# Own-token decay projections as split one-pass products, with the norm factor applied by VectorE

**Profiler page.** How to read it: one execution, slowest core, us unless ns; L and a number is a source line. 1 busy time by engine, 2 the same in 40 slices (tenths; PEclk the granted TensorE clock), 3 DMA queues, 4 the chain that set the end, 5 groups by cost and what they waited for, 6 DMA issues and landing times.

```text
span 862.3 us, 15086 instructions; the slowest of 8 cores (860.1 to 862.3 us)
## 1 busy us (share of the span) xinstructions
PE 843.4 (98%) x6348; PEld 801.8 (93%) x6348; DVE 411.2 (48%) x710; ACT 288.7 (33%) x475; POOL 16.4 (2%) x37
## 2 busy tenths in 40 slices
PE   5999999999999999999999999999999999999996
PEld 5888999989999899998999999999999998999995
DVE  4779751174411744117431777562525322465664
ACT  5672442235322153221522341051304333322333
POOL 0000000000000000000003000000000000000000
PEclk9999999999999999999999999899999999999998
DMA  8600321002210022100215865129897582999980
GB/s 249 191 35 0 107 90 50 1 2 93 104 50 1 1 99 98 50 1 1 106 42 166 271 216 190 50 81 288 252 291 245 188 245 58 311 341 340 336 276 25
DMA packets 19904, 119.38 MB, mean 138 GB/s; under 512 B 3674, under 2 KB 4314, under 8 KB 6398
## 3 DMA queue, kind: packets, MB, share of 16 engines
q1 hardware_dynamic: 18456, 115.76, 40.9%
q0 software_dynamic: 944, 2.13, 0.8%
q10 hardware_dynamic: 438, 0.53, 0.2%
HBM read 117.87 MB, written 0.52 MB: 137 GB/s over the span
## 4 chain that ended last, share of the span: by engine, by line
PE 90%; DVE 5%; ACT 2%; issue 2%; DMA 0%; DVEq 0%; ACTq 0%; POOL 0%
PE ps L498 84%; PE ps L591 4%; PE ps L596 2%; DVE wlo L1371 0%; ACT whi L922 0%; DMA hT<-in_key_mask 0%; DVE wlx L1371 0%; DVE kcv L1562 0%; DVE kcv L1564 0%; DVE grow L1497 0%; ACT grow L999 0%; ACT whx L922 0%; DVE kwn L1671 0%; DVE kpre L1544 0%; DVE gtmp L1397 0%
## 5 line engine op out<-in xcount | busy, mean ns | idle before, releaser
L498 PE MATMUL ps<-whi,zhi 128*128 128x256 f32 (+1 forms) x608 | 174.0, 286 | 0.0
L498 PE MATMUL ps<-wlo,zhi 128*128 128x256 f32 (+1 forms) x608 | 172.0, 283 | 0.0
L498 PE MATMUL ps<-whi,zlo 128*128 128x256 f32 (+1 forms) x608 | 172.0, 283 | 0.0
L498 PEld LDWEIGHTS ps<-wlo,zhi 128*128 128x128 f32 x608 | 116.6, 192 | 0.6 <-issue 0.2
L498 PEld LDWEIGHTS ps<-whi,zhi 128*128 128x128 f32 x608 | 116.6, 192 | 0.7 <-issue 0.2
L498 PEld LDWEIGHTS ps<-whi,zlo 128*128 128x128 f32 x608 | 116.6, 192 | 0.0
L1371 DVE TENSOR_TENSOR wlo<-raw,whi 128x1024 fp32r<-128x1024 f32 x40 | 48.6, 1224 | 137.0 <-ACT whi L922 136.8
L498 PE MATMUL ps<-zw,raw 128*128 128x130 f32 (+1 forms) x864 | 100.1, 275 | 0.0
L498 PEld LDWEIGHTS ps<-zw,raw 128*128 128x128 f32 x864 | 98.5, 191 | 0.3
L498 PE MATMUL ps<-zhi,whi 128*128 128x512 f32 x208 | 80.3, 392 | 0.0
L498 PE MATMUL ps<-zhi,wlo 128*128 128x512 f32 x208 | 79.7, 390 | 0.0
(11 more groups left out here) (373 smaller groups left out, 1290.3 us busy)
## 6 DMA issues: line engine op xcount, KB each, us to landing
raw<-in_w_UG SPq DMA_DIRECT2D x11, 1024.0 KB, 10.4
rawd<-in_w_DN SPq DMA_DIRECT2D x11, 1024.0 KB, 9.0
raw<-in_w_MG SPq DMA_DIRECT2D x6, 1024.0 KB, 5.9
raw_late<-in_w_UA SPq DMA_DIRECT2D x6, 1024.0 KB, 10.5
raw<-in_w_UA SPq DMA_DIRECT2D x5, 1024.0 KB, 10.5
xall<-in_x_all SPq DMA_DIRECT2D x8, 512.5 KB, 12.4
raw<-in_w_K SPq DMA_DIRECT2D x4, 1024.0 KB, 4.7
raw<-in_w_B SPq DMA_DIRECT2D x4, 1024.0 KB, 7.6
```

The lines of the kernel that those rows point to most:

```text
L498: return pe.matmul(o, l, r, start=start, stop=stop)
```

**Old kernel.**

| | us |
|---|---|
| median of 3 runs | 865.88 (865.74 to 867.11) |
| the profiled execution, its own time | 864.07 |
| its span on the slowest core (core 4) | 862.3 |
| spans of the other cores | 860.1 to 862.2 |
| PE busy | 843.4 |
| DVE busy | 411.2 |
| ACT busy | 288.7 |

**Task.**

```python
z = rmsnorm(x, norm_mix_g[l])
proj = z @ w_in[l]
...
f_fwd = lb[0] + (1.0 - lb[0]) * jax.nn.sigmoid(to_heads(hg_ff, HG_HEADS).astype(f32))
f_bwd = lb[1] + (1.0 - lb[1]) * jax.nn.sigmoid(to_heads(hg_fb, HG_HEADS).astype(f32))
o_fwd = hgrn2_scan(q_h, 1.0 - f_fwd, v_h, jnp.log(f_fwd))
o_bwd = flip(hgrn2_scan(flip(q_h), flip(1.0 - f_bwd), flip(v_h), flip(jnp.log(f_bwd))))
```

**Modification.**

`Bw` and `Fw` are computed from the split operands. PE multiplies each half panel's `whi` and `wlo` (stationary) with 130 columns of `zhi` and `zlo` (moving): 16 products of three one-pass matmuls, 48 records, where there were 16 fp32 products of two records, 32. The window needs token 0 behind token 1023, so `zhi`, `zlo` and `rs` get one more column, which DVE copies. As the split x lacks the token's factor, DVE multiplies PSUM with `rs` into a fp32 tile `ownf` (laid over the part of `Cst` that belongs to the last head), releases the PSUM pair and raises `own_raw`; ACT's sigmoids wait for `own_raw` and read `ownf`. The half panels of `F` stay in use until `Fw` instead of `S`, and SP no longer waits for `Bw` and `Fw` before it loads over a raw panel.

```diff
     if w in ("B", "F"):
-        return AT[("S", j)], h == 0
+        return AT[("S" if w == "B" else "Fw", j)], h == 0
...
+        ownf = Cst[:, ML_HEADS - 1, :, :, 0:WIN]
...
-            zhi = sb("zhi", [P, KT, SEQ], F32R, c)
-            zlo = sb("zlo", [P, KT, SEQ], F32R, c)
+            zhi = sb("zhi", [P, KT, SEQ + 1], F32R, c)
+            zlo = sb("zlo", [P, KT, SEQ + 1], F32R, c)
...
-                    if q[0] in ("B", "F") or (*q, 1) not in HALF_NO:
+                    if (*q, 1) not in HALF_NO:
                         sp.wait_ge(pe_done, LAST[q] + 1)
...
+            def own_decays(n, w, j):
+
+                for h in range(2):
+                    pe.wait_ge(lo_done, HALF_NO[(w, j, h)] + 1)
+                    hi, lo = [half_part(t, w, j, h) for t in (whi, wlo)]
+                    for c in range(2):
+                        o, cols = pair_of(n)[:, c * WIN:(c + 1) * WIN], slice(c * P, (c + 1) * P)
+                        for k in range(KT // 2):
+                            zh, zl = zhi[:, 4 * h + k, OTHER - 1:], zlo[:, 4 * h + k, OTHER - 1:]
+                            mm(o, hi[:, k, cols], zh, h == 0 and k == 0 and c == 0, False)
+                            mm(o, hi[:, k, cols], zl, False, False)
+                            ins = mm(o, lo[:, k, cols], zh, False, h == 1 and k == KT // 2 - 1 and c == 1)
+                    if h == 0 and w == "F":
+                        ins.then_inc(mid_step, 1)
+                return ins
...
                     pe.wait_ge(zw_done, 1)
-                    return window(n, (kind[0], j), zw[:, :, 1:1 + WIN], WIN)
+                    return own_decays(n, kind[0], j)
...
             def window_decays(n, kind, j):
 
-                done(n)
                 d = 0 if kind == "Bw" else 1
-                src = pair_of(n)[:, 0:2 * WIN].rearrange("p (c t) -> p c t", c=2)
+                src = ownf[:, d]
+                act.wait_ge(own_raw, 2 * j + d + 1)
...
-                line(TS(zw[:, :, 0:2], zw[:, :, 0:2], halo[:], None, ALU.mult))
+                line.free(TS(zw[:, :, 0:2], zw[:, :, 0:2], halo[:], None, ALU.mult))
+                for t in (zhi, zlo):
+                    line.free(dve.tensor_copy(t[:, :, SEQ], t[:, :, 0]))
+                line.free(dve.tensor_copy(rs[:, SEQ:], rs[:, 0:1]))
+                dve.wait_ge(dve_line, line.n)
...
+                elif kind in ("Bw", "Fw"):
+                    d = 0 if kind == "Bw" else 1
+                    done(n)
+                    line(TT(ownf[:, d], pair_of(n)[:, 0:2 * WIN].rearrange("p (c t) -> p c t", c=2),
+                            rs[:, OTHER - 1:].rearrange("p (o t) -> p o t", o=1).to_broadcast([P, 2, WIN]), ALU.mult))
+                    dve.sem_inc(f, 1)
+                    dve.sem_inc(own_raw, 1)
```

More of the change, by code:

```diff
@@ L268, in build @@
         wgr = view(Sst, 0, [P, KT], [1, P])
+        ownf = Cst[:, ML_HEADS - 1, :, :, 0:WIN]
         with ExitStack() as c:
-            zhi = sb("zhi", [P, KT, SEQ], F32R, c)
-            zlo = sb("zlo", [P, KT, SEQ], F32R, c)
+            zhi = sb("zhi", [P, KT, SEQ + 1], F32R, c)
+            zlo = sb("zlo", [P, KT, SEQ + 1], F32R, c)
             whi = sb("whi", [P, EARLY_SLOTS, D], F32R, c)
             wlo = sb("wlo", [P, EARLY_SLOTS, D], F32R, c)
-            rs = sb("rs", [P, SEQ], F32, c)
+            rs = sb("rs", [P, SEQ + 1], F32, c)
             mrow = sb("mrow", [ROWS, 4], F32, c)
@@ L409, in build @@
                              "p_done", "m_h", "m_sq")]
+        own_raw = sem("own_raw")
         y_m, y_h, mem_sq, mem_z, mem_hi, mem_lo, kx_done, vx_done, mg_done, x2_done, nsq, nrs, u_done = [
@@ L970, in window_decays @@
             def window_decays(n, kind, j):
-                done(n)
                 d = 0 if kind == "Bw" else 1
-                src = pair_of(n)[:, 0:2 * WIN].rearrange("p (c t) -> p c t", c=2)
+                src = ownf[:, d]
+                act.wait_ge(own_raw, 2 * j + d + 1)
                 line.free(A_(Fx[:, d, 2 * j:2 * j + 2], ends(src), ACT.Sigmoid))
-                A_(F[:, d, 2 * j * P:(2 * j + 2) * P].rearrange("p (c t) -> p c t", c=2), src[:, :, 1:1 + P], ACT.Sigmoid).then_inc(free[PAIR[n]], 1)
-                act.wait_ge(free[PAIR[n]], TURN[n] + 1)
+                line.free(A_(F[:, d, 2 * j * P:(2 * j + 2) * P].rearrange("p (c t) -> p c t", c=2), src[:, :, 1:1 + P], ACT.Sigmoid))
                 act.wait_ge(act_line, line.n)
@@ L1034, in _ @@
                 act.wait_ge(x_ld[k], 16)
-                A_(zhi[:, k], slab(k), ACT.Copy, scale=col[:, C_MIX + k:C_MIX + k + 1]).then_inc(z_hi, 1)
+                A_(zhi[:, k, 0:SEQ], slab(k), ACT.Copy, scale=col[:, C_MIX + k:C_MIX + k + 1]).then_inc(z_hi, 1)
                 if k >= SQUARES:
@@ L1458, in low @@
                 dve.wait_ge(z_hi, k + 1)
-                STT(zlo[:, k], xall[:, k, bass.ds(at(offset, 0), SEQ)], c_(C_MIX + k), zhi[:, k], ALU.mult, ALU.subtract).then_inc(z_lo, 1)
+                STT(zlo[:, k, 0:SEQ], xall[:, k, bass.ds(at(offset, 0), SEQ)], c_(C_MIX + k), zhi[:, k, 0:SEQ], ALU.mult, ALU.subtract).then_inc(z_lo, 1)
             def add_squares(k):
@@ L1496, in norms @@
                 dve.wait_ge(g_rows, 2)
-                line(TT(grow[:, :, 0:SEQ], grow[:, :, 0:SEQ], rs[0:ROWS].rearrange("p (o t) -> p o t", o=1).to_broadcast([ROWS, 2, SEQ]), ALU.mult))
+                line(TT(grow[:, :, 0:SEQ], grow[:, :, 0:SEQ], rs[0:ROWS, 0:SEQ].rearrange("p (o t) -> p o t", o=1).to_broadcast([ROWS, 2, SEQ]), ALU.mult))
                 dve.tensor_copy(grow[:, :, SEQ:], grow[:, :, 0:1]).then_inc(g_normed, 1)
```

**Effect.** The kernel now needs 1.5% more time.

| | before, us | changed, us |
|---|---|---|
| median of 4 runs each | 865.81 (864.08 to 867.11) | 878.64 (877.39 to 879.18) |
| the profiled execution, its own time | 864.07 | 878.22 |
| its span on the slowest core | 862.3 (core 4) | 876.4 (core 3) |

The changed kernel is slower: a ratio of 1.0147, with a 95% interval from 1.0126 to 1.0169, 12.8 us.

The account below looks back on a forecast made before the run. PE, busy for 98% of the span, was taken to bound the kernel. Steps in heads 1 to 3 (-2.07 us) and head 0 with a clock fall (+3.5) gave +1.4, 867.3 us; range 864.2 to 881.

Parts of the forecast that it names:

- the third rival: Own-token products on PE: weight load sets the pace, 115 ns each, +14.9 us, 880.8 us; chance 0.14.
- the forecast itself: Whole kernel: +1.4 us, 867.3 us, called no change leaning to slower; chance 0.60.
- The price of a one-pass product of 130 columns: PE's own-token steps: 67.2 ns a product, 0.34 us less a step, six steps in heads 1 to 3 save 2.07.
- Its argument against: Said against weight load setting the pace: narrow transposes need less for the same 128 columns of weights, 81 ns each.
- Head 0's loss: DVE and ACT chain ahead of `Kst`: ACT 1.8 us later, PE idles 3.1, loss 2.4, or 3.5 with the clock fall.
- The clock: Behind PE's 3.1 us idle in head 0 the clock falls, at least on the slowest core, costing 1.7 us.
- At nothing: Parts taken to cost 0: three column copies, DVE's product for `Bw` in heads 1 to 3, x rows of 1025 columns.
- The sum: Whole kernel: -2.07 us in heads 1 to 3 plus 3.5 in head 0, +1.4 in all.

Follow-up runs that it names:

- e5: Changed kernel with weights of 64 channels instead of 128 in each own-token product, the other 64 left out: 865.31 us, ratio 1.0004 to the kernel before.
- e8: Kernel before with only the new hand-over (DVE copies PSUM to the fp32 tile, ACT's sigmoids wait), fp32 products, rows of 1024: 868.57 us in its one run.
- e10: Changed kernel without the products of `whi` with `zlo`, 32 one-pass products a step instead of 48: 868.47 us, ratio 1.004 to the kernel before.
- e6: Kernel before with only the rows of the two split x tiles lengthened from 1024 to 1025 columns: 865.08 us, ratio 1.000.
- e9: Changed kernel with two matmuls a product instead of three, `whi` once with 260 moving columns, DVE adding the halves: 869.7 us, ratio 1.0057 to the kernel before.
- e1: Changed kernel with 66 moving columns instead of 130 in each own-token product: a step of 5.36 us, 112 ns a record; total not read, lower clock.
- e2: Changed kernel with 192 moving columns instead of 130 in each own-token product: a step of 5.42 us, 113 ns a record; total not read, lower clock.
- e7: Kernel before with only the rows of the two split x tiles lengthened from 1024 to 1028 columns: 865.65 us, ratio 1.0004.

**Why the prediction was wrong.**

The time lies in the stated range only because the range had been drawn up to the third rival; the forecast itself, 867.3 us and no change, did not come, and its mechanism failed in one step.

- **The price of a one-pass product of 130 columns** is that step. The forecast extended the line through 256 and 512 columns to 130 and took 67.2 ns; the product measured 112. The line is that of streaming, and e5 with 64 ns comes near it at 130 columns once the load is short. But with 128 columns of weights 66, 130 and 192 moving columns cost the same, so that the load of the next product, and not the streaming, sets the pace there. A step grew by 1.82 us in place of shrinking by 0.34. This is the third rival, with 112 ns in place of its 115, which had been given a chance of 0.14.
- Its argument against, that narrow transposes take 81 ns "for the same 128 columns of weights", did not hold: their weights have 2 rows where the products have 128, and why they are quicker was not tried. The rows that bore on it were the other one there, a fp32 record with one column at 115 ns, and the earlier trace rows, one with 130 columns at 111.6: a price that does not depend on the columns, as the runs then found for one pass. The Trainium skill (TensorE: Matmul & The Clock Gate, "LDWEIGHTS (loading the stationary operand)") puts a load at its number of columns over 1.2 ns, an estimate of 107 ns for 128 columns, and the runs come near it: 112 in sequence. Its 81 ns for each pair (same page, "Back-to-back issue gap") is not what these fp32r products showed, at 128 columns of weights or at 64.
- **Head 0's loss** was sized right and does not occur. ACT's decays are 1.75 us late in the changed kernel (1.8 forecast), and the hand-over alone costs 2.44 or 3.36 us (e8; 2.4 and 3.5 forecast). But in the changed kernel PE takes 3.64 us longer over `Bw` and `Fw` and is the last to arrive: from the start of `Bw` to the end of `Kst` it takes 26.95 us against 24.47, 2.5 more.
- **The clock** falls behind an idle of 3.0 us on all eight cores (e5), and behind one of 2.5 us on five of eight (e8). But it also falls on five of eight behind one of 1.9 us (e10), so the length of the idle alone, by which the forecast expected it, does not decide. A fall lengthened the two `Kst` by 1.3 to 1.6 us on most cores of e5 and by 2.8 on the slowest (1.7 forecast). In the changed kernel PE does not idle there, and the clock stays at 1.00 on all cores.
- **At nothing**: the product for `Bw` is hidden in heads 1 to 3, as PE's waits show, and no wait of PE came from the three column copies, which were not tried by themselves. The longer rows were not nothing for the single product, though nothing in sum (e6).
- **The sum** with the measured terms: six steps at +1.82, 10.9; head 0, 2.5; 13.4 in all, where the profiled executions differ by 14.15 and the medians by 12.8. The shares of the rest, some tenths, were not taken apart further.
- Had the price been 64 ns, the forecast would have stood: e5 is that case, with 865.31 us, no change (+0.2 us), where the forecast had +1.4. Its chain gives -0.35 and -0.71 us for the two pieces of head 1 that hold `Bw` and `Fw`, and from `Bw` to the end of `Kst` in head 0 it takes 28.44 us on the slowest core, 4.0 more: the gain and the loss nearly cancel, as the forecast had it.

**What to carry to other kernels.**

Before a product is split into more passes, count its weight loads: here a run of narrow matmuls went at the pace of the load of the next stationary tile, and the line through the wide ones did not hold for them. A fp32 product had two loads, the split one three, so it lost; merging two passes over one load (e9) gave most of that back. And an instruction put into a hand-over costs what stands behind it in every queue down to the engine that sets the pace, which one run with the hand-over alone measures.

**What the runs showed of the hardware.**

- A one-pass matmul with 128 columns of weights takes 112 to 113 ns in sequence with 66, 130 or 192 moving columns (e1, the changed kernel, e2), and 64 ns with 64 columns of weights and 130 moving ones (e5).
- The length of a row in the tile of x changed the pace of products that read it, by -1.4 to -1.8 ns where it is stationary (256 moving columns of weights) and by 5 to 6 where it moves (512 columns; e6, e7). Which property of the addresses does this stays open: 1025 and 1028 columns do nearly the same.
- After the same idle the granted clock fell on five cores and stayed at 1.00 on the other three of one execution, behind 2.5 us (e8) and behind 1.9 us (e10). What decides between them is open.
